# Mixture of experts, end of the layer: rows of the last two experts added by TensorE, both copies of the sums joined ahead of the last down product

## What was changed

Experts 62 and 63 are both brought to their tokens by one-hot products, accumulated in PSUM, and expert 62's indirect add is gone. Copy 0 is read back once expert 60's add is in, copy 1 once expert 61's is. The joins of tiles 0 to 2 stand on VectorE ahead of its weighing of expert 63, those of tiles 3 and 4 on GpSimd. The identity products are gone: VectorE adds PSUM to the joined rows in a pass that also gives the row sum, which ScalarE's mean pass gave before. TensorE does expert 62's share of tile 0 ahead of expert 63's down product. The sample's norm moves to ScalarE and GpSimd, and its store comes last. Extra jobs use one-hot products too.

```diff
-    f_at = lambda i: place(m, EXPERT_FLOATS * (1 + i), 2, D)
-    f = [f_at(i)[:, 0, :] for i in range(NT)]
+    DONE_FIRST, DONE_SECOND = (E - 6) % SLOTS, (E - 5) % SLOTS
+    f = [place(m, EXPERT_FLOATS * DONE_FIRST + i * D, D) for i in range(TM)] + [place(m, EXPERT_FLOATS * DONE_SECOND + NT * D, D)]
+    f_odd = [place(m, EXPERT_FLOATS * DONE_SECOND + i * D, D) for i in range(NT)]
...
+    def join(eng, engine, i):
+        n = TOK_TILES[i][1]
+        eng.wait_ge(f_loaded, 16 * NT)
+        eng.wait_ge(odd_loaded[i], 16)
+        return engine.tensor_tensor(f[i][0:n, :], f[i][0:n, :], f_odd[i][0:n, :], ALU.add)
+
+    def sum_of(q, i, c):
+        t0, n = TOK_TILES[i]
+        out = f_sum[i][:, c * 512:(c + 1) * 512] if i < TM else sample_sum[c][0:n, :]
+        return nc.tensor.matmul(out, one_hot[q][:, t0:t0 + n], y_rows[q][:, c * 512:(c + 1) * 512],
+                                start=(q == LAST - 1), stop=(q == LAST))
...
     def sync(sp):
-        sp.wait_ge(added[1], 16 * (E // 2 - 1))
-        for i in ORDER:
-            sp.dma_start(f_odd[i][0:n, :], m.scr_f[1][t0:t0 + n, :]).then_inc(odd_loaded[i], 16)
-        each_job(sp, body)
-        sp.wait_ge(gu_done, E)
-        sp.wait_ge(added[0], 16 * (E // 2))
-        sp.wait_ge(overflow_over, 1)
-        for i in ORDER:
-            sp.dma_start(f[i][0:n, :], m.scr_f[0][t0:t0 + n, :]).then_inc(f_loaded[i], 16)
+        for copy, home, loaded in ((0, f, [f_loaded] * NT), (1, f_odd, odd_loaded)):
+            sp.wait_ge(added[copy], 16 * (E // 2 - 1))
+            for i in (0, 1, 3, TM, 2):
+                sp.dma_start(home[i][0:n, :], m.scr_f[copy][t0:t0 + n, :]).then_inc(loaded[i], 16)
+        each_job(sp, body)
+        # stores in the order 0, 1, 2, 3, TM
...
     def tensor(pe):
+            if q == LAST:
+                pe.wait_ge(one_hot_ready, 2)
+                pe.wait_ge(y_act, LAST)
+                sum_of(LAST - 1, 0, 0)
+                pe.wait_ge(y_dve, LAST)
+                sum_of(LAST - 1, 0, 1)
             down(pe, Job(q))
...
+        sum_of(LAST - 1, TM, 0)
+        pe.wait_ge(y_act, E)
+        sum_of(LAST, 0, 0)
+        pe.wait_ge(y_dve, E)
+        sum_of(LAST, 0, 1).then_inc(f_summed, 1)
+        sum_of(LAST, TM, 0)
+        sum_of(LAST - 1, TM, 1)
+        sum_of(LAST, TM, 1).then_inc(f_summed, 1)
+        for i in (1, 2, 3):
+            ...
+            for c in range(2):
+                sum_of(LAST - 1, i, c)
+                last = sum_of(LAST, i, c)
+            last.then_inc(f_summed, 1)
...
     def vector(dve):
+            if q == LAST:
+                for i in range(TM - 1):
+                    ch.link(join(dve, nc.vector, i))
             weigh_dve(dve, Job(q))
...
+        def add_sum(i):
+            dve.wait_ge(f_summed, i + 1 if i == 0 else i + 2)
+            if i == TM - 1:
+                dve.wait_ge(joined_pool, 1)
+            ch.link(nc.vector.scalar_tensor_tensor(f[i], f_sum[i], 1.0, f[i], ALU.mult, ALU.add, accum_out=aggr[:, i, 0:1]))
+            nc.vector.tensor_scalar(aggr[:, i, 0:1], aggr[:, i, 0:1], 1.0 / D, None, ALU.mult).then_inc(sums_added, 1)
+        add_sum(0)
+        scale_row(0)
+        for i in range(TM):
+            if i + 1 < TM and i > 0:
+                add_sum(i + 1)
+                scale_row(i + 1)
+            invert_root(i if i < 2 else i + 1, i)
+            shift_row(i)
+            if i == 0:
+                add_sum(1)
+                scale_row(1)
+            if i == 1:
+                sample_root()
...
     def scalar(act):
+        squares(act, 0); root(act, 0, 0)
+        # sample_rows <- sample_sum, then wait joined_pool 3 and the sample's mean pass
+        squares(act, 1); root(act, 1, 1)
+        squares(act, TM); root(act, 2, TM)
+        squares(act, 2); root(act, 3, 2)
+        act.wait_ge(inverted, 2)
+        nc.scalar.activation(f_scaled[TM][0:B, :], f[TM][0:B, :], ACT.Identity, scale=aggr[0:B, TM, 3:4], bias=shift[0:B, :]).then_inc(sample_scaled, 1)
+        squares(act, 3); root(act, 4, 3)
...
     def gpsimd(pool):
-        for q in range(LAST):
+        for q in range(LAST - 1):
...
+        for i in (TM - 1, TM):
+            join(pool, nc.gpsimd, i).then_inc(joined_pool, 1)
+        pool.wait_ge(sample_copied, 1)
+        nc.gpsimd.tensor_tensor(f[TM][0:B, :], f[TM][0:B, :], sample_rows[0:B, :], ALU.add).then_inc(joined_pool, 1)
+        pool.wait_ge(sample_scaled, 1)
+        nc.gpsimd.tensor_tensor(f_scaled[TM][0:B, :], f_scaled[TM][0:B, :], ln2_g[0:B, :], ALU.mult).then_inc(sample_scaled, 1)
+        nc.gpsimd.tensor_tensor(f_scaled[TM][0:B, :], f_scaled[TM][0:B, :], ln2_b[0:B, :], ALU.add).then_inc(sample_scaled, 1)
```

More of the change, by code:

```diff
@@ L2271, in experts @@
     o_hid = hid[:, 0]
-    o_y_list = y_list[:, 0, :]
+    o_y_list = view(m.arena, m.AT_X1 + 2 * D, D)[0:CAP]
+    o_of = view(m.x_area, D, TT)[0:CAP]
+    o_behind = view(m.x_area, D + TT, 1)[0:CAP]
     o_member = m.member[:, 0]
@@ L2286, in experts @@
     o_added = sem("o_added")
-    f_at = lambda i: place(m, EXPERT_FLOATS * (1 + i), 2, D)
-    f = [f_at(i)[:, 0, :] for i in range(NT)]
-    f_scaled = [f_at(i)[:, 1, :] for i in range(NT)]
-    up_rows = m.expert_up[SLOTS - 1].rearrange("p k f -> p (k f)").rearrange("p (n d) -> p n d", n=2)
-    f_odd = [m.expert_down[1][:, 0, :], m.expert_down[1][:, 1, :], up_rows[:, 0, :], up_rows[:, 1, :], m.expert_down[SLOTS - 1][:, 0, :]]
+    o_of_ready = sem("o_of_ready")
+    o_summed = sem("o_summed")
+    DONE_FIRST, DONE_SECOND = (E - 6) % SLOTS, (E - 5) % SLOTS
+    f = [place(m, EXPERT_FLOATS * DONE_FIRST + i * D, D) for i in range(TM)] + [place(m, EXPERT_FLOATS * DONE_SECOND + NT * D, D)]
+    f_odd = [place(m, EXPERT_FLOATS * DONE_SECOND + i * D, D) for i in range(NT)]
+    f_scaled = [place(m, EXPERT_FLOATS * 1 + i * D, D) for i in range(NT)]
+    f_unused = [place(m, EXPERT_FLOATS * 2 + 2 * i * D, 2, D) for i in range(NT)]
     f_sum = (pl.rearrange("p b n -> p (b n)"), pgu.rearrange("p b n -> p (b n)"), pyl.rearrange("p b n -> p (b n)"),
              pl.rearrange("p b n -> p (b n)"))
-    f_unused = [place(m, EXPERT_FLOATS * (1 + i) + KD * FE, 2, D) for i in range(TM)] + [m.expert_down[2]]
     LAST = E - 1
     ORDER = (0, NT - 1) + tuple(range(1, TM))
[L2298 to L2301, removed]
+    y_rows = {q: y_list[:, q % 2, :] for q in (LAST - 1, LAST)}
+    tokens = view(m.arena, AT_X - TT, TT)[0:CAP]
+    one_hot = {q: view(m.x_area, (q % NB) * RUNS * QW, TT)[0:CAP] for q in (LAST - 1, LAST)}
     sample_sum = (px[0], px[1])
+    sample_rows = place(m, EXPERT_FLOATS + NT * D, D)
     ln2_g, ln2_b = (m.expert_down[(E - SLOTS) % SLOTS][:, i, :] for i in range(2))
@@ L2306, in experts @@
     aggr = view(m.arena, 32, NT, 4)
-    f_loaded = [sem(f"f_loaded{i}") for i in range(NT)]
+    shift = view(m.arena, 17, 1)
+    f_loaded = sem("f_loaded")
     odd_loaded = [sem(f"f_odd_loaded{i}") for i in range(NT)]
     tokens_ready = sem("tokens_ready")
-    of_last_ready = sem("of_last_ready")
-    joined_dve = sem("joined_dve")
+    one_hot_ready = sem("one_hot_ready")
     joined_pool = sem("joined_pool")
-    sample_joined = sem("sample_joined")
+    sums_added = sem("sums_added")
+    sample_copied = sem("sample_sum_copied")
+    sample_scaled = sem("sample_scaled")
     f_summed = sem("f_summed")
@@ L2331, in each_job @@
                     body(k, ex)
[L2333 to L2342, removed]
     def squares(act, i):
@@ L2345, in squares, with root @@
         n = TOK_TILES[i][1]
-        nc.scalar.activation(f_unused[i][0:n, 1, :], summed(i), ACT.Square, scale=-1.0, bias=aggr[0:n, i, 0:1],
+        nc.scalar.activation(f_unused[i][0:n, 1, :], f[i][0:n, :], ACT.Square, scale=-1.0, bias=aggr[0:n, i, 0:1],
                              accum_out=aggr[0:n, i, 1:2]).then_inc(square_ready, 1)
-    def scale_row(dve, i):
+    def root(act, at, i):
         n = TOK_TILES[i][1]
-        src = summed(i)
-        nc.vector.scalar_tensor_tensor(f_scaled[i][0:n, :], src, aggr[0:n, i, 0:1], ln2_g[0:n, :],
-                                       ALU.subtract, ALU.mult).then_inc(scaled, 1)
@@ L2355, in invert_root @@
-    def invert_root(dve, at, i):
-        n = TOK_TILES[i][1]
[L2357 to L2365, removed]
+        act.wait_ge(square_ready, at + 1)
@@ new lines, in root, with scale_row, shift_row @@
+        nc.scalar.activation(aggr[0:n, i, 2:3], aggr[0:n, i, 1:2], ACT.Sqrt, scale=1.0 / D, bias=m.eps_ln[0:n, :]).then_inc(rooted, 1)
+    def scale_row(i):
+        nc.vector.scalar_tensor_tensor(f_scaled[i], f[i], aggr[:, i, 0:1], ln2_g, ALU.subtract, ALU.mult).then_inc(scaled, 1)
+    def shift_row(i):
+        nc.vector.scalar_tensor_tensor(f_scaled[i], f_scaled[i], aggr[:, i, 3:4], ln2_b, ALU.mult, ALU.add).then_inc(out_ready, 1)
+    def join(eng, engine, i):
+        n = TOK_TILES[i][1]
+        eng.wait_ge(f_loaded, 16 * NT)
+        eng.wait_ge(odd_loaded[i], 16)
```

(173 more changed lines are left out.)

## What the kernel has to compute

```python
yb = lax.map(block_fn, ...)      # (silu(x @ gate[e]) * (x @ up[e])) @ down[e] * weight, per expert's tokens
routed = jax.ops.segment_sum(yb.reshape(P, -1), buf_t, num_segments=T)
shared = (jax.nn.silu(x2d @ sh_gate) * (x2d @ sh_up)) @ sh_down
...
f = shared + routed
x = layer_norm(ALPHA * x + f, ln2_g, ln2_b)
```

## The kernel as it stood

| | us |
|---|---|
| timed, median of 3 (lowest to highest) | 1083.57 (1081.64 to 1086.56) |
| the profiled execution's own time | 1074.9 |
| its span | 1073.1 |
| PE (TensorE products) busy | 1021.0 (95%) |
| DVE (VectorE) busy | 706.8 (66%) |
| POOL (GpSimd) busy | 323.2 (30%) |
| ACT (ScalarE) busy | 227.7 (21%) |

### Profiler output for the unedited kernel

How to read it: one execution, slowest core, us unless ns; L and a number is a source line. 1 busy time by engine, 2 the same in 40 slices (tenths; PEclk the granted TensorE clock), 3 DMA queues, 4 the chain that set the end, 5 groups by cost and what they waited for, 6 DMA issues and landing times.

```text
span 1073.1 us, 32871 instructions
## 1 busy us (share of the span) xinstructions
PE 1021.0 (95%) x14466; PEld 739.9 (69%) x14467; DVE 706.8 (66%) x1543; ACT 227.7 (21%) x472; POOL 323.2 (30%) x330
## 2 busy tenths in 40 slices
PE   8999999789889999999999999999999999999985
PEld 6877888566654458587767777777777777777752
DVE  0789969789777696975568555556555655555416
ACT  2155612022357312011111111011111111111114
POOL 2000010000000001355546454445455554544312
PEclk9999999899889999999999999999999999999998
DMA  7221223350057529599999999999999999999963
GB/s 229 76 63 40 59 60 85 41 164 7 7 178 274 170 86 369 199 352 380 388 381 392 373 384 391 393 382 389 386 387 391 392 385 388 385 382 384 370 235 140
DMA packets 92045, 282.74 MB, mean 263 GB/s; under 512 B 22553, under 2 KB 49690, under 8 KB 67062
## 3 DMA queue, kind: packets, MB, share of 16 engines
q1 hardware_dynamic: 74685, 243.55, 58.9%
q0 software_dynamic: 16272, 33.84, 12.3%
q10 hardware_dynamic: 944, 3.24, 0.9%
HBM read 260.93 MB, written 36.25 MB: 277 GB/s over the span
## 4 chain that ended last, share of the span: by engine, by line
PE 66%; DVE 9%; ACT 2%; issue 1%; DMA 1%; POOLq 0%; DVEq 0%; SPq 0%
PE ph L2387 32%; PE ph L2415 21%; PE ph L1553 3%; PE ph L1571 2%; DVE w_exp L167 2%; PE ph L1696 1%; PE pst L1467 1%; DMA scr_f<-arena,row 1%; PE pz_late L1511 0%; DVE w_exp L2364 0%; PE pz_late L1512 0%; DVE w_exp L2352 0%; PE pt L921 0%; PE pz_late L1594 0%; PE pst L1546 0%
## 5 line engine op out<-in xcount | busy, mean ns | idle before, releaser
L2387 PEld LDWEIGHTS ph<-arena,w_exp 128*64 128x64 f32 x8192 | 340.3, 138 | 50.6 <-issue 47.6
L2387 PE MATMUL ph<-arena,w_exp 128*64 128x96 f32 x8192 | 352.3, 247 | 1.3 <-DVE arena L2372 1.3
L965 POOL DMA_INDIRECT x_area<-scr_x,piece_row x192 | 196.1, 1021 | 240.5 <-PE ph L2387 98.8
L2415 PE MATMUL ph<-w_exp,arena 128*96 128x512 f32 x512 | 235.1, 602 | 1.2 <-DVE arena L2405 1.2
L511 PE MATMUL pz<-w_exp 128*128 128x260 f32 x672 | 156.7, 391 | 0.3 <-ACT w_exp L326 0.3
L2415 PEld LDWEIGHTS ph<-w_exp,arena 128*96 128x96 f32 x512 | 78.2, 162 | 110.3 <-issue 102.2
L511 PEld LDWEIGHTS pz<-w_exp 128*128 128x128 f32 x672 | 128.5, 194 | 22.8 <-issue 2.7
L2433 DVE TENSOR_SCALAR arena<-ph,row_weight 96x512 f32<-96x512 f32 x64 | 47.8, 747 | 138.0 <-PE ph L2415 138.0
L2442 POOL DMA_INDIRECT scr_f<-arena,row x63 | 95.3, 1513 | 60.4 <-issue 40.3
L2396 ACT ACTIVATE arena<-ph 128x192 f32<-128x192 f32 x64 | 21.1, 330 | 409.8 <-PE ph L2387 403.2
L2372 DVE STREAM_TRANSPOSE arena<-x_area 128x768 f32<-128x768 f32 x64 | 104.1, 1627 | 1.8 <-DMA x_area<-scr_x,piece_row 1.5
(11 more groups left out here) (400 smaller groups left out, 1044.0 us busy)
## 6 DMA issues: line engine op xcount, KB each, us to landing
w_exp<-in_exp_up_dram SPq DMA_DIRECT2D x64, 1024.0 KB, 27.6
w_exp<-in_exp_down_dram SPq DMA_DIRECT2D x64, 1024.0 KB, 29.1
w_exp<-in_exp_gate_dram SPq DMA_DIRECT2D x64, 1024.0 KB, 25.0
w_exp<-in_w_in_dram SPq DMA_DIRECT2D x22, 512.0 KB, 3.9
w_exp<-in_x_prompt_dram SPq DMA_DIRECT2D x8, 512.0 KB, 5.4
w_exp<-in_w_out_dram SPq DMA_DIRECT2D x2, 2048.0 KB, 11.2
w_exp<-scr_f SPq DMA_DIRECT2D x8, 512.0 KB, 5.2
x_area<-scr_x,piece_row POOLq DMA_INDIRECT x192, 6.4
```

Source lines behind the costliest of these rows:

```text
L965: nc.gpsimd.indirect_dma_start(m.x_pieces[:, s, r, :], None, m.scr_x1.rearrange("t (q c) -> (t q) c", q=QUADS), bass.IndirectOffsetOnAxis( ...
L2387: last = nc.tensor.matmul(pgu[64 * half:64 * half + 64, s % 2, (2 * part + j) * CAP:(2 * part + j + 1) * CAP], w[job.slot][:, k, f0:P * ha ...
L2415: last = nc.tensor.matmul(pyl[0:CAP, c, :], hid[:, s % 2, j, :], m.expert_down[job.slot][:, j, c * 512:(c + 1) * 512], start=(j == 0), sto ...
```

## A guess before measuring

A chain of waits gated by copy 1, then VectorE's row passes, set the end: first sum 1046.5, plus 17.7 us and 3 us store, 1067.2; sample perhaps last, end 1068. Predicted 1078.2 us timed, 8 in 10 within 1074.5 to 1082.

## Measured

The edit cost 0.95% of the run time.

| | before | changed |
|---|---|---|
| timed, median (10 runs each) | 1084.86 us | 1095.46 us |
| ratio to before, 95% interval | | 1.0095 [1.0073, 1.0117] |
| span of the profiled execution | 1073.1 | 1094.3 |
| mean granted TensorE clock | 0.977 | 0.959 |
| VectorE starts to weigh expert 62 | 1033.57 | 1044.67 |

What follows compares the result with a forecast made beforehand.

Steps and rivals of the forecast that it cites:

- the first tile's sum: Behind the expert loop: whole near 1046.5 us instead of 1052.25, 5.7 us earlier, with expert 62's row add removed.
- the strongest way to no gain: Joins precede the last weighing: copy 1 landing 3 us later and GpSimd passes stretching to 4 us give 1084 us timed.
- when copy 1 is in: Loads issued 1 to 2 us after 1034.83, taking 3.8 to 8.6 us; the fifth lands at about 1043.5.
- The third join and the product behind it: After copy 1's landings: three joins (3.43 us for two), expert 63's weighing 0.75 us, then a product 0.9 us.
- a wait or two: VectorE's four tiles behind the first sum: 17 us of passes, 17.7 us with these waits.
- GpSimd's passes over the sample: Two passes behind the sample's ScalarE pass, 3.31 us for one before; sample ends about 21.5 to 23 us after first sum.
- the sample might end last: The sample, now ending on GpSimd, finishes near 1068.5 us; about 5 of 5.7 us gain remain.
- 3 us of store: The store behind VectorE's tile passes at the end: 3 us, ending at 1067.2 us.
- The passes on VectorE: Behind the first sum, each tile costs three wide passes of 1.28 us and small ones, 4.2 us.

## Review

### Why the prediction was wrong

It said 1078.2 us, a gain of 5.4 us. The kernel became 1% slower (ratio 1.0095, interval 1.0073 to 1.0117): the stretch from VectorE's weighing of expert 62 to the end of the profiled execution grew from 39.5 us (41.2 in a second profile) to 49.6 us, where the forecast had 34.4. Of these 15 us, 6.5 lie ahead of the first tile's sum, forecast 12.9 us after that weighing began and whole at 19.4. The rest lies behind it.

**The main cause: the joins stand ahead of the last weighing on VectorE's in-order queue.** VectorE weighs its half of expert 63 only after its third join, and that join waits for the load of copy 1 that lands last. The weighing starts at 1061.23 us, while the product that it weighs was done by 1052.8. TensorE idles 7.25 us for it, and then VectorE idles 4.28 us for TensorE. With the weighing put ahead of the joins and nothing else altered, the ratio is 1.0014 (interval 0.999 to 1.0038) and the stretch 43.4 us, 6.2 us less. With the two copies loaded in the other order, which ends the third join 7.2 us later, the stretch is 59.0 us.

**The step that failed first: when copy 1 is in.** The prediction saw this queue order, and named a later landing of copy 1 as the strongest way to no gain. But it put the fifth load's landing at 1043.5, 9.9 us after expert 62's weighing began. It measured 14.4 us (1059.03 less 1044.67). The issue was 1 to 2 us late as said, and somewhat more: expert 61's add took 8.39 us with copy 0's loads beside it, and 6.05 us with these loads moved behind it, so copy 1's first load was issued 3.6 us after that weighing began instead of 1.3. The larger part is the load itself. The trace of before had loads of up to 8.6 us each, and the fifth is issued 1.7 us behind the first. The prediction counted about 7 us from the first issue to the last landing, where 10.75 were measured (1048.28 to 1059.03). So the first sum came no earlier than before (19.4 us against 18.7), where 5.7 us of gain were forecast.

The third join and the product behind it, priced at about 1.3 and 0.9 us, took 2.05 and 2.08 us; both belong to the next two steps.

**The step that failed second: TensorE behind the wait was priced at its full clock, and only for tile 0.** The prediction took 0.9 us for the product and gave all waits of VectorE behind it, "a wait or two", 0.7 us. Eight products stand between the last weighing and tile 1's whole sum. After 7.25 us of idleness TensorE was granted 0.50 of its clock, the level of 1.2 GHz, until 1069, and the first four of them took 7.27 us. Tile 0's product took 2.08 us, and VectorE waited 4.28 us for tile 1. The trace of before held the sign: behind its own wait four product instructions took 3.58 us at 0.50, and later ones of the same shape 1.88 us. Seven more products, their results unused, placed in the wait kept the clock at 1.00, the product took 1.11 us and the wait for tile 1 was 1.76 us: 3.5 us back. The Trainium skill, TensorE: Matmul & The Clock Gate, section "What's actually happening", says that throttled is the default and activity releases it; this trace agrees, with 0.50 behind the idle stretch and 1.00 again after products had run.

**The step that failed third: GpSimd's passes over the sample were priced only as themselves.** The prediction counted their length, since the sample might end last, and allowed for VectorE to slow them, but not for what they do to VectorE. Two VectorE passes beside them took 3.45 and 3.17 us where one alone takes 1.28. Without the two GpSimd passes both are back at 1.28 us, which is 4.06 us, and the ratio is 1.0053 (interval 1.0022 to 1.0083). The third join, beside GpSimd's join of tile 3, took 2.04 us in place of 1.23. This too stood in the trace of before: the second of its three joins, beside a GpSimd pass, took 2.30 us, the others 1.23 and 1.21. The sample itself did not set the end: its last pass ended at 1087.8, VectorE's at 1090.3. The Trainium skill, SBUF — State Buffer, section "Who interferes with whom", says that a VectorE instruction with two SBUF inputs contends with a GpSimd instruction that reads SBUF, and one with at most one SBUF input outside the 2-port modes does not. The runs agree on both halves: with the weighing put first, beside a GpSimd pass of 2.60 us, the VectorE pass that adds PSUM to SBUF took 1.22 us and the one behind it with two large SBUF inputs 1.93 us. Here lies a cost of the change itself: before, the first layer-norm pass read its rows from PSUM, and now it reads SBUF. The second pass had two SBUF inputs before too, but there no GpSimd pass ran beside it.

**What else differed, and what was right.** The stretch behind VectorE's last pass, priced at 3 us of store, took 4.0 us in every version of the change. The passes on VectorE, alone, are as priced (1.23, 1.28 and 1.28 us per tile). With the weighing ahead of the joins and the two GpSimd passes left out, the kernel takes 0.9966 of before (interval 0.994 to 0.9992), 39.6 us from the weighing of expert 62 to the end. So with these two harms out, the change brings a few tenths of a per cent at most, and this version still leaves out the gain and bias of the sample's norm. By its trace the late landing of copy 1 keeps the rest of the forecast gain away: there too the third join ends 16.7 us after that weighing began, where the forecast had about 11. No version was measured in which both copies are in as early as forecast. The share of the third wide VectorE pass in that was not measured by itself.

### What to carry to other kernels

Before an instruction that waits for a late load is placed on an engine's queue, look at what stands behind it there: a short instruction on which another engine depends belongs ahead of it. Price a wait twice where TensorE stands idle in it for several us, once for its length and once for the products after it: here 7.25 us of idleness cost 3.5 us more at half the clock. And work moved to GpSimd is not free while VectorE runs passes with two SBUF inputs: here 5.55 us of GpSimd passes cost VectorE 4.06 us.

### What the runs showed of the hardware that was not expected

- The last packets of a load come late. Between 1055.5 and 1059 only 23 packets were left of copy 1, 0.08 MB, at a DMA share of 5.5%, and the third join waited for them. That share is near that of a single DMA engine of sixteen; whether it was one, and why it ran behind, stays open.
- An 8 x 1024 pass on GpSimd takes about as long as a 128 x 1024 one: 2.33 us with VectorE idle, and 2.35 and 3.20 us beside VectorE's passes, against 2.53 us in the profile of before.
- The granted clock between 300 and 350 us differs from run to run of the same code (0.90 and 0.80 in the two profiles of the kernel before, 0.73 in the changed one). Over all eight profiles the weighing of expert 62 starts later the lower it is: 1033.57 and 1036.70 at 0.90, 1039.98 at 0.83, 1041.52 at 0.80, 1044.64 to 1045.75 at 0.73. What sets it stays open. A difference of two spans says little here, where a stretch counted from a common event in the tail does.
